# Splitting weights into hi and lo by whole loads: 2048 columns per instruction instead of 1024

## What was changed

One ScalarE instruction and one VectorE instruction now split a whole load (two slabs, 2048 columns per partition); they are issued at the odd slab of the pair, once the slot of the odd slab is free. `hi_ready` and `lo_ready` count pairs, and TensorE waits for the pair before either of its slabs. Slots, loads and everything else are as they were.

```diff
@@ class Place
+    def pair(self, offset):
+
+        n = (self.start + offset) // 2
+        return n if self.i is None else self.i * (self.per // 2) + n
@@ load
-                    sp.wait_ge(lo_ready, place.slab(offset - 2 * LOADS + 2))
+                    sp.wait_ge(lo_ready, place.pair(offset - 2 * LOADS) + 1)
@@ slab (TensorE)
-                pe.wait_ge(lo_ready, place.slab(offset + 1))
+                pe.wait_ge(lo_ready, place.pair(offset) + 1)
@@ round_slab (ScalarE)
-                if n >= TOTAL:
+                if n >= TOTAL or n % 2 == 0:
                     return
-                if n % 2 == 0:
-                    act.wait_ge(raw_landed[n // 2 % LOADS], place.turn(offset) * 16 + 16)
+                act.wait_ge(raw_landed[n // 2 % LOADS], place.turn(offset) * 16 + 16)
                 if n >= SLOTS:

                     act.wait_ge(slab_done, place.slab(offset - SLOTS + 1))
-                nc.scalar.activation(w_hi[:, n % SLOTS], raw[:, n // 2 % LOADS, n % 2 * 2:n % 2 * 2 + 2, :],
-                                     ACT.Copy).then_inc(hi_ready, 1)
+                at = n % SLOTS - 1
+                nc.scalar.activation(w_hi[:, at:at + 2].rearrange("p s j n -> p (s j) n"),
+                                     raw[:, n // 2 % LOADS], ACT.Copy).then_inc(hi_ready, 1)
@@ split_slab (VectorE)
-                if n >= TOTAL:
+                if n >= TOTAL or n % 2 == 0:
                     return
-                dve.wait_ge(hi_ready, place.slab(offset + 1))
-                nc.vector.tensor_tensor(w_lo[:, n % SLOTS], raw[:, n // 2 % LOADS, n % 2 * 2:n % 2 * 2 + 2, :],
-                                        w_hi[:, n % SLOTS].bitcast(F32), ALU.subtract).then_inc(lo_ready, 1)
+                dve.wait_ge(hi_ready, place.pair(offset) + 1)
+                at = n % SLOTS - 1
+                nc.vector.tensor_tensor(w_lo[:, at:at + 2].rearrange("p s j n -> p (s j) n"),
+                                        raw[:, n // 2 % LOADS],
+                                        w_hi[:, at:at + 2].rearrange("p s j n -> p (s j) n").bitcast(F32),
+                                        ALU.subtract).then_inc(lo_ready, 1)
```

## What the kernel has to compute

```python
SEQ, D_MODEL, D_FF = 256, 2048, 5632
def swiglu(x, w_gate, w_up, w_down):
    return (jax.nn.silu(x @ w_gate) * (x @ w_up)) @ w_down

x = x + 0.5 * swiglu(rmsnorm(x, g1), w_gate1, w_up1, w_down1)
proj = rmsnorm(x, g) @ w_in               # 16 heads of q, k, v, forget logits, two gates
...                                       # dilated attention, forgetting attention
merged = sigmoid(g_d + b_d) * (y_dil @ w_proj_dil) + sigmoid(g_f + b_f) * (y_fox @ w_proj_fox)
x = x + merged @ w_out
x = x + 0.5 * swiglu(rmsnorm(x, g2), w_gate2, w_up2, w_down2)
return rmsnorm(x, final_norm)
```

## The kernel as it stood

| | |
|---|---|
| median of 3 runs | 2164.37 us (2164.27 to 2164.43) |
| profiled execution: span | 2162.9 us |
| TensorE busy | 2135.5 us (99%) |
| VectorE busy | 1205.8 us (56%) |
| ScalarE busy | 958.0 us (44%) |
| ScalarE `w_hi`, 128x1024, x752 | mean 1060 ns |
| ScalarE square, 128x512, x32 | mean 618 ns, and 186 ns to read its sum |
| VectorE `xres` add of `add_down`, 128x512, x208 | mean 682 ns |
| VectorE scaling of x, 128x512, x24 | mean 682 ns |
| TensorE's waits for other engines in the list of waits | 14.5 us in 7 |
| of those, for `w_lo` | 4.6 us in 2, the longest 4.1 us |

### Profiler output for the unedited kernel

The page is one execution under the profiler, slowest core; times in us unless marked ns, Lnnn a source line. Parts: engine busy times, 40 slices in busy tenths (PEclk is TensorE's granted clock), DMA queues, the critical chain, the costliest instruction groups (busy, mean ns, idle before and its releaser), DMA issues.

```text
span 2162.9 us, 25800 instructions
## 1 busy us (share of the span) xinstructions
PE 2135.5 (99%) x9715; PEld 1773.2 (82%) x9715; DVE 1205.8 (56%) x1316; ACT 958.0 (44%) x1115; POOL 0.2 (0%) x4
## 2 busy tenths in 40 slices
PE   7999999999999999999999999999999999999997
PEld 6888888888888888888888888888888888888886
DVE  5555555555555754444455655665555555555556
ACT  5443444443444444554454444454444444434444
POOL 0000000000000000000000000000000000000000
PEclk9999999999999999999999999999999999999999
DMA  7555555555555555545445665655555555555552
GB/s 258 185 190 194 194 189 186 188 193 194 192 182 189 175 174 181 188 156 171 156 161 193 204 204 188 204 180 189 192 194 193 185 185 192 194 194 185 186 193 97
DMA packets 204642, 402.87 MB, mean 186 GB/s; under 512 B 8576, under 2 KB 8752, under 8 KB 204464
## 3 DMA queue, kind: packets, MB, share of 16 engines
q1 hardware_dynamic: 202032, 401.64, 55.2%
q10 hardware_dynamic: 2560, 0.55, 0.1%
HBM read 400.06 MB, written 2.10 MB: 186 GB/s over the span
## 4 chain that ended last, share of the span: by engine, by line
PE 96%; DVE 1%; ACT 1%; issue 1%; DMA 0%; ACTq 0%; SPq 0%; DVEq 0%
PE ps L402 31%; PE ps L404 31%; PE ps L403 31%; PE ps L456 1%; ACT w_hi L720 0%; DVE w_lo L952 0%; ACT xT_hi L727 0%; ACT chunk_buf L740 0%; DVE xres L1009 0%; DVE hidden L962 0%; PE ps L517 0%; PE ps L578 0%; DVE xT_lo L968 0%; PE ps L568 0%; DMA xres<-in_x 0%
## 5 line engine op out<-in xcount | busy, mean ns | idle before, releaser
L952 DVE TENSOR_TENSOR w_lo<-raw,w_hi 128x1024 fp32r<-128x1024 f32 x752 | 920.8, 1226 | 910.0 <-ACT w_hi L720 909.7
L720 ACT ACTIVATE w_hi<-raw 128x1024 fp32r<-128x1024 f32 x752 | 796.1, 1060 | 1098.1 <-PE ps L404 1092.6
L402 PE MATMUL ps<-w_hi,xT_hi 128*128 128x512 f32 x2048 | 802.7, 392 | 6.1 <-DVE w_lo L952 4.6
L404 PE MATMUL ps<-w_hi,xT_lo 128*128 128x512 f32 x2048 | 797.9, 390 | 0.0
L403 PE MATMUL ps<-w_lo,xT_hi 128*128 128x512 f32 x2048 | 797.5, 389 | 0.0
L402 PEld LDWEIGHTS ps<-w_hi,xT_hi 128*128 128x128 f32 x2048 | 385.0, 188 | 85.0 <-issue 5.2
L404 PEld LDWEIGHTS ps<-w_hi,xT_lo 128*128 128x128 f32 x2048 | 384.8, 188 | 80.8
L403 PEld LDWEIGHTS ps<-w_lo,xT_hi 128*128 128x128 f32 x2048 | 385.0, 188 | 78.0
L402 PE MATMUL ps<-w_hi,hT_hi 128*128 128x512 f32 x736 | 286.6, 389 | 0.0
L404 PE MATMUL ps<-w_hi,hT_lo 128*128 128x512 f32 x736 | 286.3, 389 | 0.0
L403 PE MATMUL ps<-w_lo,hT_hi 128*128 128x512 f32 x736 | 286.3, 389 | 0.0
(11 more groups left out here) (135 smaller groups left out, 680.8 us busy)
## 6 DMA issues: line engine op xcount, KB each, us to landing
raw<-in_ffn_w_gate SPq DMA_DIRECT2D x88, 1024.0 KB, 5.0
raw<-in_ffn_w_up SPq DMA_DIRECT2D x88, 1024.0 KB, 5.0
raw<-in_ffn_w_down SPq DMA_DIRECT2D x88, 1024.0 KB, 5.0
raw<-in_w_in SPq DMA_DIRECT2D x80, 1024.0 KB, 4.9
raw<-in_w_out SPq DMA_DIRECT2D x16, 1024.0 KB, 5.0
raw<-in_w_proj_dil SPq DMA_DIRECT2D x8, 1024.0 KB, 4.9
raw<-in_w_proj_fox SPq DMA_DIRECT2D x8, 1024.0 KB, 4.9
xres<-in_x SPq DMA_DIRECT2D x4, 512.0 KB, 7.5
```

The source lines that it names most:

```text
L402: nc.tensor.matmul(acc, hi, w_hi[:, s, j], start=first and j == 0, stop=False)
L404: done = nc.tensor.matmul(acc, lo, w_hi[:, s, j], start=False, stop=last and j == 1)
L720: nc.scalar.activation(w_hi[:, n % SLOTS], raw[:, n // 2 % LOADS, n % 2 * 2:n % 2 * 2 + 2, :], ACT.Copy).then_inc(hi_ready, 1)
L952: nc.vector.tensor_tensor(w_lo[:, n % SLOTS], raw[:, n // 2 % LOADS, n % 2 * 2:n % 2 * 2 + 2, :], w_hi[:, n % SLOTS].bitcast(F32), ALU.sub ...
```

## A guess before measuring

TensorE was taken to bound the kernel; 18 us of down-stage stalls, 14 at boundaries and 1.9 at the start made 34 us, shaded to 29, giving 2193 us, range 2177 to 2212.

## Timing with the edit

| | before | after |
|---|---|---|
| median | 2164.38 us (2164.27 to 2164.43) | 2209.89 us (2209.40 to 2211.99) |
| span of the profiled execution | 2162.9 us | 2207.9 us |
| ScalarE busy, instructions | 958.0 us, 1115 | 886.8 us, 739 |
| VectorE busy, instructions | 1205.8 us, 1316 | 1146.7 us, 940 |

A forecast was written before the change was run, and what follows sets the result against it.

The forecast's parts named there:

- TensorE bounds, fewer instructions buy nothing: Whole kernel: TensorE is 99% busy and VectorE idles 910 us beside the splits, so saved instructions gain nothing.
- 1.92 and 2.31 us for 2048 columns: Merged splits: expected lengths of the ScalarE and VectorE instructions, extrapolated from 512 and 1024 columns.
- The weights keep 1.0 us of slack, plain wide stages and attention don't stall: Pairs are ready some 4.25 us after release and needed at 5.24; plain wide stages shouldn't stall, attention costs 0.
- Two stalls per down stage from the adds: Down stages: adds end near 5.5 us, banks wanted at 5.24; two stalls in each of 23 stages, about 18 us.
- 9.0 us a pair in `last_down` against 6.4: Stage boundaries: a closed chain from hi to next hi outlasts TensorE's need; 6 us at two boundaries, 2 last, 14 us.
- 1.9 us at the start: Filling at the start: the first pair takes 4.2 us rather than 2.3, costing 1.9 us more.
- Shading the sum from 34 to 29 us: Total loss lowered because the down-stage stalls rest on a quarter of a microsecond, giving 2193 us.
- The strongest way to the other side: Adds end before 5.24 us, boundaries hide in slack, only the start costs: about 2166 us; within 0.2% had chance 0.06.

## Looking back

### Why the prediction held, and which of its sizes were off

Main cause: merging two splits into one makes ScalarE's piece 1.92 us and VectorE's 2.29 us long, and VectorE does its other work in program order behind them. The adds that empty the PSUM banks of a down stage ended 3.5 us after their banks were full before the change and 5.44 us after it, while TensorE wants those banks at 5.24 us. With the adds alone put ahead of the split, and the long instructions kept, the kernel went from 2209.89 to 2180.96 us: 28.9 of the 45.5 us. With the same order at the stage boundaries it went to 2169.65 us: 11.3 more, of which 1.4 us is a stretch of half clock that only the former had in its profiled execution. The remaining 5.3 us over before are mostly at the start, by the trace alone.

Forecast were 2193 us (2177 to 2212) and slower; measured were 2209.89 us, near the upper end. The forecast added up stalls in the down stages, waits at the boundaries and the filling at the start to 18 + 14 + 1.9 = 34 us and took off 5; the traces put 30.3 + 9.9 + 4.8 = 45 us in their places. The way was right; that the time still lies in the range is owed to its width, as the largest term was too small by 12 us. Point by point:

- *TensorE bounds, fewer instructions buy nothing*: right. ScalarE and VectorE were busy 130 us less, and TensorE gained nothing from it.
- *1.92 and 2.31 us for 2048 columns, extrapolated from 512 and 1024*: measured 1.916 and 2.292. The Trainium skill, "VectorE: DVE Perf Modes", section on the TRN2 errata, has a float32 `tensor_tensor` on N columns take (N+151)/0.96 ns, 2291 for 2048; the trace agrees (2292).
- *The weights keep 1.0 us of slack, plain wide stages and attention don't stall*: right. In a down stage the pair was whole 1.0 us before TensorE could start on it. TensorE's distance to the kernel before grew by 0.0 us over the projections and attention of both mixers, and with the adds moved ahead of the split by 0.0 in the chunk loops too.
- *Two stalls per down stage from the adds, 0.3 us and 0.1 to restart, 18 us*: the mechanism was right, the term too small: 30.3 us by the trace. Inside a stage the stall was 0.33 and 0.12 us, as put, in 20 of the 23 stages. At its end, where TensorE goes over the loop's back edge, it was 0.86 to 0.91 and 0.13, because that wait stands in front of the back edge. The forecast had no term for this. In FFN 2 alone, the wait moved past the back edge brought the time from an add's end to the first matmul from 0.70 to 0.13 us, and that FFN's loss from 13.5 to 8.7 us. At 17 passages over a back edge, and in part at the 3 where a loop is left, it makes up about 10 of the missing 12 us.
- *9.0 us a pair in `last_down` against 6.4, 14 us at the boundaries*: the cycle was right, its size too large. Measured were 8.41 us a pair, mostly because the squares took 1.22 us and not 1.6, and 6.34 where TensorE sets the pace; the traces have 9.9 us there. Three times 2.6 less 1.0 is also 6.8 us, not the 6 put for a boundary.
- *1.9 us at the start*: the first matmul did come 1.8 us later, but the first 16 slabs lost 4.8. Of the rest, 1.1 us is the clock: TensorE's matmuls were 0.427 us apart instead of 0.227 until 22.8 us, before only until 18.7. Another 1.2 is a wait for the scaled x, which stands behind a long split there too (2.71 us idle instead of 1.48), and 0.7 came at the ninth slab, where TensorE waited for `w_lo`. This is read from traces alone.
- *Shading the sum from 34 to 29 us for an 0.26 us margin*: the wrong way. The stall was there in every looped stage, at 0.33 us.
- *The strongest way to the other side, adds ending before 5.24 us*: they ended at 5.44. Such a case exists: with only ScalarE back in halves they ended at 4.58 us, and the kernel took 2180.33 us. With only VectorE back in halves they ended at 5.51 us and it took 2211.09. So it was the later start of the split, by ScalarE's longer piece, that took the adds over the edge, not VectorE's longer instruction.

### What to carry to other kernels

Before merging instructions on an engine that isn't the bottleneck, look not at its busy time but at what stands behind the merged piece in its program: when that work ends after its release, and when the bottleneck engine wants it. Work that is ready at once (here adds on full banks) belongs ahead of a piece that first has to wait for another engine; here this hid it in a wait of 1.95 us and gave back 40 of 45 us. And keep a wait that may really block off the end of a loop body: at its head it costs only itself.

### What the runs showed of the hardware

- A loop's back edge on TensorE was invisible while the wait before it passed at once: before the change the compare-and-branch at 194.93 us ran while the queued matmuls started every 0.23 us. Once that wait blocked, 0.70 us lay between its release and the next matmul instead of 0.13, of which the compare-and-branch record took 0.22. Where the loop is left, that record took 0.08 us and the stall was 0.54 us instead of 0.87. The Trainium skill, "Advanced Engine Details and Errata", section Control Flow Timing, gives about 108 ns for a compare-and-branch; the record here is twice that where the branch is taken, and the passage as a whole costs 0.57 us.
- TensorE restarted after a short wait gave its second matmul 0.33 us after the first, instead of 0.227, and lost 0.12 us within the slab, at a granted clock of 1.0.
- The same wait can end with the clock at either level. After 2.84 us idle at the boundary to FFN 2 the granted clock was 0.5 (1.2 GHz) in one execution, and 1.0 (2.4 GHz) after 2.81 us idle at the same place in another; the slab took 4.41 us against 2.84. Such a stretch cost a slab 1.4 to 1.6 us, which is as large as effects that these runs were made to tell apart.
